# Stick-breaking attention: logits one projection block further back, and half of wout moved ahead of the last suffix sum

### What does this kernel compute?

```python
D_MODEL, SEQ, SB_HEADS, SB_HEAD_DIM, SB_Q_BLOCK = 1024, 256, 16, 64, 128

def stick_breaking_mixer(xn, w_qkv, w_o):
    b, s, _ = xn.shape
    qkv = (xn @ w_qkv).reshape(b, s, 3, SB_HEADS, SB_HEAD_DIM)
    q, k, v = [qkv[:, :, i].transpose(0, 2, 1, 3).astype(jnp.float32) for i in range(3)]
    ...
    def one_block(args):
        qb, start = args
        z = jnp.einsum('bhqd,bhkd->bhqk', qb, k) * scale
        q_pos = start + jnp.arange(SB_Q_BLOCK)
        mask = key_pos[None, :] < q_pos[:, None]
        log_beta = jax.nn.log_sigmoid(z)
        log_1m_beta = jnp.where(mask, jax.nn.log_sigmoid(-z), 0.0)
        suffix = lax.cumsum(log_1m_beta, axis=3, reverse=True) - log_1m_beta
        weights = jnp.where(mask, jnp.exp(log_beta + suffix), 0.0)
        return jnp.einsum('bhqk,bhkd->bhqd', weights, v)
    ...
    return o @ w_o
```

### What does the change do?

In the schedule of layers 0 and 3, the first pair now has query block 1 ahead of its logits, and each further logits stand one projection block later relative to the projections; the two v halves come before logits 6 and 7. Mixes 4 and 5 stand behind the last logits. A new step `wouta` does the first four of eight row tiles of wout for tile 0, between mix 5 and the last suffix sum; `wout` then leaves these out. The two parts of the softplus of the last pair go to another buffer, since mixes 4 and 5 now write where they lay.

```diff
--- before.py
+++ after.py
@@ -215,19 +215,21 @@
             add("tblk", ("sq", 0), 1, 2, which)
             add("scales", layer, 1)
             add("tblk", ("sk", 0), 1, 2, which)
-            add("logits", 0, 0, 0, which)
-            for c in range(1, 7):
-                add("tblk", (("sk", "sq")[c % 2], (c + 1) // 2), 1, 2, which)
-                add("suffix", c - 1, 0, 0, which)
-                if 0 <= c - 2 < 4:
+            for c in range(8):
+                if c < 6:
+                    add("tblk", (("sq", "sk")[c % 2], c // 2 + 1), 1, 2, which)
+                else:
+                    add("nhalf", ("sv", c - 6), 2 * (7 - c), 2, which)
+                if c > 0:
+                    add("suffix", c - 1, 0, 0, which)
+                if 2 <= c < 6:
                     add("mixv", c - 2, 1, 0, which)
                 add("logits", c, 0, 0, which)
-            add("nhalf", ("sv", 0), 2, 2, which)
-            add("suffix", 6, 0, 0, which)
-            add("logits", 7, 0, 0, which)
-            add("nhalf", ("sv", 1), 0, 2, which)
+            for c in (4, 5):
+                add("mixv", c, 1, 0, which)
+            add("wouta", layer + 1, 0, 0, which)
             add("suffix", 7, 0, 0, which)
-            for c in range(4, 8):
+            for c in (6, 7):
                 add("mixv", c, 1, 0, which)
         elif layer == 1:
             for d in ("cc", "cu", "cb"):
@@ -585,7 +587,11 @@
         WX1 = XS[:].rearrange("p a b -> p (a b)")[:, 0:1536].rearrange("p (a b) -> p a b", a=4)
 
         NEGR = OTh[:, 7, P:2 * P]
-        SPH, SPL2 = (x[:, 4:7, :].rearrange("p a b -> p (a b)").rearrange("p (a b) -> p a b", a=2) for x in (OTh, OTl))
+
+        def soft_parts(h):
+            hi, lo = (XTh[:, 0:3, :], XTl[:, 0:3, :]) if h // 2 == 7 else (OTh[:, 4:7, :], OTl[:, 4:7, :])
+            return [x.rearrange("p a b -> p (a b)")[:, 384 * (h % 2):384 * (h % 2) + 384] for x in (hi, lo)]
+
 
         def weights_of(h):
             return (WX0, WX1)[h // 4 % 2][:, h % 4, :]
@@ -1524,7 +1530,7 @@
                         heads_tr(XS, 4, mixed[1])
                     if mixed and j % 2 == 0:
                         done_wait(pe, mixed[0] + j // 2)
-                    for t in range(NT):
+                    for t in range(1 if heads else 0, NT):
                         ins = product(j, t)
                     ins.then_inc(used, 1)
 
@@ -1814,6 +1820,14 @@
                                       xs_(OT, 4 * (kind == "b") + kc), kc == 0, kc == 3)
                     fin(ins, u)
                     nx += kind == "a"
+                elif s.name == "wouta":
+                    pe.wait_ge(h_ready, nh)
+                    pe.wait_ge(logits_free, SBH * s.sb + 14)
+                    for j in range(4):
+                        tile_ready(s.k + j)
+                        done_wait(pe, mixed[j])
+                        for c in range(2):
+                            mm3(ACC[:, c, :], xs_(OT, j, 0, P), w(s.k + j, 512 * c, 512 * c + 512), j == 0, False)
                 elif s.name == "wout":
                     if a == 0:
                         pe.wait_ge(mod_used, len(MODS))
@@ -2000,8 +2014,9 @@
                         pe.wait_ge(logs_ready, nlogs)
                         b, sp = ACC[:, h % 4, :], SPB[:, h % 4, :]
                         mm(b[:, P:S], cst("neg_one"), sp[:, S:S + P], False, True, skip_group_check=True)
-                        mm(b[:, 0:384], NEGR, SPH[:, h % 2, :], False, True, skip_group_check=True)
-                        mm(b[:, 0:384], NEGR, SPL2[:, h % 2, :], False, True, skip_group_check=True)\
+                        hi, lo = soft_parts(h)
+                        mm(b[:, 0:384], NEGR, hi, False, True, skip_group_check=True)
+                        mm(b[:, 0:384], NEGR, lo, False, True, skip_group_check=True)\
                             .then_inc(z_full, 1)
                 elif s.name == "mixv":
                     for x in steps:
@@ -2908,10 +2923,10 @@
                         link(dve.scalar_tensor_tensor(SPB[:, b, :], ACC[:, b, 0:384], 0.0, LN[:, b, :],
                                                       ALU.max, ALU.add))
                         sync()
-                        link(dve.tensor_copy(SPH[:, b % 2, :], SPB[:, b, :]))
+                        hi, lo = soft_parts(2 * a + b % 2)
+                        link(dve.tensor_copy(hi, SPB[:, b, :]))
                         sync()
-                        dve.tensor_tensor(SPL2[:, b % 2, :], SPB[:, b, :], SPH[:, b % 2, :].bitcast(F32),
-                                          ALU.subtract).then_inc(logs_ready, 1)
+                        dve.tensor_tensor(lo, SPB[:, b, :], hi.bitcast(F32), ALU.subtract).then_inc(logs_ready, 1)
                 elif s.name == "mixv":
                     ev_lo(u, OTl[:, a, :], OTh[:, a, :], bank(u)[:, 0:S])
                 elif s.name == "tblk":
```

### What does the profiler show before the change?

One profiled execution on the slowest core, in us unless ns is written; L12 is line 12 of the kernel. 1 busy time (PEld: TensorE's weight loads), 2 busy tenths in 40 slices (PEclk: granted clock), 3 DMA queues, 4 the chain that ended last, 5 costly groups with the idle time before them and its releaser, 6 DMA issues.

```text
span 1894.4 us, 30210 instructions
## 1 busy us (share of the span) xinstructions
PE 1814.0 (96%) x10998; PEld 1575.6 (83%) x10998; DVE 1248.4 (66%) x1690; ACT 1078.9 (57%) x1546; POOL 87.9 (5%) x81
## 2 busy tenths in 40 slices
PE   6999999799999989999989999999999999999998
PEld 3897788688878869799979889988789997978997
DVE  5677666789989956565556665556565556656555
ACT  6555665478778747554453454455554445755443
POOL 2000000100000000100010000010110001000000
PEclk8899999899999989999999999999999999999999
DMA  8655754389989943465555565554355555435552
GB/s 332 141 162 199 250 173 134 111 304 375 365 324 376 356 143 112 134 199 189 188 177 157 167 200 189 188 177 146 126 172 188 181 190 178 132 112 190 188 188 78
DMA packets 104328, 373.67 MB, mean 197 GB/s; under 512 B 12968, under 2 KB 13552, under 8 KB 104226
## 3 DMA queue, kind: packets, MB, share of 16 engines
q1 hardware_dynamic: 101010, 362.29, 56.2%
q0 software_dynamic: 3216, 9.97, 2.2%
HBM read 369.06 MB, written 3.15 MB: 196 GB/s over the span
## 4 chain that ended last, share of the span: by engine, by line
PE 87%; DVE 5%; ACT 5%; issue 2%; DMA 1%; POOL 0%; SPq 0%; DVEq 0%; ACTq 0%; POOLq 0%
PE work L1397 54%; PE acc L1397 31%; ACT s_whi L756 2%; DVE s_wlo L763 2%; PE work L1406 2%; ACT s_xth L955 1%; DMA s_raw<-in_weights 1%; ACT s_xf L1168 1%; DVE s_xtl L2248 0%; DVE s_h L2237 0%; ACT s_arena L931 0%; POOL s_rs L813 0%; DVE s_arena L2480 0%; DVE s_xs L2229 0%; ACT s_xf L1015 0%
## 5 line engine op out<-in xcount | busy, mean ns | idle before, releaser
L763 DVE TENSOR_TENSOR s_wlo<-s_raw,s_whi 128x1024 fp32r<-128x1024 f32 x666 | 802.1, 1227 | 425.7 <-ACT s_whi L756 424.7
L756 ACT CAST s_whi<-s_raw 128x1024 fp32r<-128x1024 f32 x684 | 702.3, 1049 | 474.6 <-PE work L1397 303.5
L1397 PE MATMUL work<-s_xth,s_whi 128*128 128x256 f32 x1696 | 486.9, 287 | 7.1 <-DVE s_wlo L763 5.5
L1397 PE MATMUL work<-s_xtl,s_whi 128*128 128x256 f32 x1696 | 482.6, 285 | 0.0
L1397 PE MATMUL work<-s_xth,s_wlo 128*128 128x256 f32 x1696 | 482.6, 285 | 0.0
L1397 PEld LDWEIGHTS work<-s_xth,s_whi 128*128 128x128 f32 x1696 | 328.1, 193 | 14.2 <-issue 12.2
L1397 PEld LDWEIGHTS work<-s_xtl,s_whi 128*128 128x128 f32 x1696 | 328.3, 194 | 1.3 <-issue 0.2
L1397 PEld LDWEIGHTS work<-s_xth,s_wlo 128*128 128x128 f32 x1696 | 328.1, 193 | 0.0
L1397 PE MATMUL acc<-s_whi,s_oth 128*128 128x512 f32 x768 | 301.4, 392 | 3.1 <-DVE s_otl L2194 3.1
L1397 PE MATMUL acc<-s_wlo,s_oth 128*128 128x512 f32 x768 | 300.0, 391 | 0.0
L1397 PE MATMUL acc<-s_whi,s_otl 128*128 128x512 f32 x768 | 299.6, 390 | 0.0
(11 more groups left out here) (319 smaller groups left out, 1680.0 us busy)
## 6 DMA issues: line engine op xcount, KB each, us to landing
s_raw<-in_weights SPq DMA_DIRECT2D x684, 512.0 KB, 4.3
s_gb<-in_brow POOLq DMA_DIRECT2D x12, 512.0 KB, 5.2
bias_rows<-s_arena POOLq DMA_DIRECT2D x1, 2048.0 KB, 46.8
s_h<-in_x SPq DMA_DIRECT2D x1, 1024.0 KB, 11.1
s_arena<-bias_rows POOLq DMA_DIRECT2D x2, 512.0 KB, 7.7
out<-s_h SPq DMA_DIRECT2D x2, 512.0 KB, 2.8
s_cst<-in_cst SPq DMA_DIRECT2D x1, 900.0 KB
s_arena<-bias_rows POOLq DMA_DIRECT2D x2, 256.0 KB, 5.6
```

The lines of the kernel that those rows point to most:

```text
L756: act.copy(whi[:, k % SPL, :], raw[:, k % RAW, :]).then_inc(hi_made, 1)
L763: eng.tensor_tensor(wlo[:, k % SPL, :], raw[:, k % RAW, :], whi[:, k % SPL, :].bitcast(F32), ALU.subtract)\
L1397: return pe.matmul(o, lhs, rhs, start=start, stop=stop, **kw)
```

### How fast was the old version?

| | |
|---|---|
| Time, median of 3 runs | 1891.1 us (1890.71 to 1891.72) |
| Time of the profiled execution | 1896.13 us, span 1894.4 us |
| PE (TensorE matmul) busy | 1814.0 us, 96% |
| DVE (VectorE) busy | 1248.4 us, 66% |
| ACT (ScalarE) busy | 1078.9 us, 57% |
| Chain that ended last | PE 87%, DVE 5%, ACT 5% |
| Exponentials of the two stages (L1222) | start from 712.7 to 729.8 us (first) up to 1679.3 us |
| Granted TensorE clock, 680 to 800 us | 1.00 of full speed |

### What was predicted before the run?

TensorE was taken as the bound, with only idle time to win: 2.2 + 1.0 - 0.2 = 3.0 us a stage, 6.0 us in all. Forecast 1885.2 us, 8 in 10 between 1883.2 and 1887.6.

### Did it help?

The edit hardly moved the run time (-0.43%).

The changed kernel took 1884.99 us (median of 7 runs, 1882.41 to 1889.45), beside 1891.72 us for the kernel before on the same chip; the ratio is 0.9957 with a 95% interval of 0.9945 to 0.997. The gain lies in the two attention stages, whose waits of TensorE are gone or cut.

The account below looks back on a forecast made before the run.

Parts of the forecast that it names:

- The bound: Whole kernel: TensorE bounds it, 96% of the span busy; no matmul, cast or load is added, so only idle time can be won.
- The first logits: Start of each attention stage: their 1.7 us wait for the eviction of the last key block they read goes.
- The seventh logits: In each attention stage: their 0.5 us wait for the last key block's eviction goes, hidden by a projection block.
- The wait for v: Before the fifth mix in each stage: 1.5 us wait for v's second half shrinks to about 0.5, winning 1.0 us.
- The filler: Before the last suffix sum: two mixes and 24 matmuls keep TensorE busy until about 781.5 us, past the softplus near 779.7.
- The feared ending: Last suffix sum or later wout tiles wait on ScalarE and VectorE some 3 us a stage: 1891 us or slightly above.
- The last mix: End of each attention stage: it comes close behind the last exponential, charged as a new wait of 0.2 us.

### Why was the prediction right?

**The main cause.** In each of the two attention stages TensorE, which sets the time, idled three times in all 3.7 us, and the change put work that was ready into those gaps: the stages shrank by 2.9 and 3.1 us, 6.0 us together, out of 1891. Forecast were 3.0 us a stage and 1885.2 us; measured were 1884.99 and, in a second set of runs, 1885.3 us. That the time came within 0.2 us of the forecast is in part luck: the kernel before had medians of 1891.7 and 1893.0 us beside these two, so the medians fell by 6.7 and 7.7 us, with intervals of 5.7 to 10.4 and 3.6 to 8.7. The lengths of the stages are the sharper proof of the size.

**The bound.** The prediction took it that no work is added and that only TensorE's idle time can be won. The stages ran at a granted clock of 1.00 before and after, with the same 733 matmuls in each. TensorE's idle time in the first fell from 3.8 to 0.5 us and its busy time rose by 0.4, which gives the 2.9.

**The first logits, 1.7 us a stage.** The forecast was that a projection block between a key block and the logits that read it hides the key block's eviction. With the first logits alone put back behind their key block the wait of 1.7 us returned, and the stages were 1.7 and 1.8 us longer. The wait was so long for a 0.68 us eviction because the split of a weight tile, 1.22 us, stood ahead of it on VectorE and took up the first 0.9 us of it.

**The seventh logits, 0.5 us.** The forecast gave it the same mechanism, for the last key block. The list of waits names nothing that ended it, but the timeline of the kernel before bears this out: the eviction ends at 756.50 + 0.68 = 757.18, and the logits start at 757.28.

```profile
756.50 0.68 DVE L2152 SCALAR_TENSOR_TENSOR s_arena<-work,s_junk 128x512 f32<-128x512 f32 x1
757.28 0.92 PE L1397 MATMUL acc<-s_arena 64*128 64x256 f32 x8 [0.51 <-issue]
```

The wait is gone from the trace of the changed kernel. No kernel put it back alone, so this share was read from the traces and not tested by itself.

**The wait for v, 1.5 us down to 0.5.** The last logits, now ahead of the fifth mix, which reads v, were to fill 1.06 us of it. The trace has 0.34 us left. With the early half of wout (the output projection of tile 0) alone, on the old order, that half filled this gap whole and the stages were 1.5 us shorter each, with the 1.7 and 0.5 us still there.

**The filler.** With the last logits moved back, the last suffix sum could come to wait for their softplus, so two mixes and half of tile 0's output projection were put in between. The prediction counted, in the times of the kernel before, that these two mixes and 24 matmuls keep TensorE busy until about 781.5 us, longer than ScalarE and VectorE need for the last softplus, about 779.7. In the trace the softplus was ready 2.1 us ahead of the suffix sum, against 1.8 by that count. How much hangs on this was measured in a kernel with the shifted logits but without the early half of wout: two waits, 2.6 us, before the last suffix sums, then 4 us at a granted clock of 0.62 and 0.53, stages 4.2 us longer than with it, and a kernel at 1894.36 us, level with the 1893.0 of before (ratio 1.0009, interval 0.9996 to 1.0022). So the gain of the shift is kept only by what was moved beside it. The feared ending, the last suffix sum or the later wout tiles waiting behind full ScalarE and VectorE queues, did not come about with the filler in place: the last wout tile was split 1.5 us before its use.

**The sizes that were a little off.** The last mix was charged 0.2 us for its exponential; the two last mixes take 1.75 us instead of 1.45, so it is 0.3. That it waits for the exponential is read from the order of the steps, as the trace names no cause. The v wait was 0.2 us smaller than forecast. The two nearly cancel.

**The gaps and the clock.** The Trainium skill, page "Perfetto Trace Analysis", section "Optimization Strategy", advises to find the gaps between slices on the engine that is optimized, see which semaphore ends them, and make those dependencies start sooner. This case's trace agrees: the list of waits names gaps of 3.7 us a stage, and closing 3.3 of TensorE's 3.8 us of idle time in the stage is what made it 2.9 us shorter, although that engine was 96% busy. After the two waits of 2.0 and 0.65 us in the kernel without the early half of wout, the granted clock fell from 1.00 to 0.62 and 0.53 and returned to 1.00 from 774 us on. The Trainium skill, page "TensorE: Matmul & The Clock Gate", section "What's actually happening", says that TensorE's clock knows two states, 1.2 and 2.4 GHz, and that activity releases the throttle. The trace agrees, as a stretch of the second stage of that kernel has exactly 0.50, the lower level:

```profile
1674.00:1676.00 2.00, 1.34 (x7) 1.03 (x7) 1.77 (x5) 0.61 (x2) 0.00 (x0) 0.75 0.00 0
1676.00:1678.00 2.00, 2.00 (x13) 1.20 (x13) 0.00 (x0) 0.49 (x1) 0.00 (x0) 0.50 0.00 0
1678.00:1680.00 2.00, 2.00 (x15) 1.46 (x13) 0.85 (x2) 0.75 (x2) 0.00 (x0) 0.90 0.04 8
```

### What carries over to other kernels?

Where the bounding engine is nearly full, list its few waits by what ends them, and put a consumer one block of independent work behind its producer: the wait is not the eviction alone, but the eviction plus what stands ahead of it in that engine's queue. Pushing a chain back moves its exposed end too, so look for a piece of the next stage whose inputs and banks are already free (here half of an output projection) and lay it there. When two profiles are compared, take stage lengths between marks in unchanged code; the spans here differed by twice the gain.

### What did the runs show of the hardware that was not expected?

Two short waits cost more than their own length. With 2.0 and 0.65 us of idle time and 0.8 us of matmuls between them, TensorE's granted clock was 0.62 and 0.53 in the next 4 us, about 1.6 us lost on top of 2.6, in both stages. In the kernel before, gaps of 1.7 and 1.5 us, each by itself, left the granted clock at 1.00. No run separates the longer wait alone from the pair.

The granted clock of the first 400 us differs between executions of the same code. The profiled executions of the kernel before and of the one with only the early half of wout had 0.98 from 100 to 200 us and reached the first stage at 690.5 and 690.0 us; the four others (the change twice, without the early half, with the first logits back) had 1.00 and reached it at 684.6 to 686.0. The first two share the old order of the later stages, which this early part does not run. The timed runs speak for chance: the kernel before alone had runs at a mean granted clock of 0.978 (six, 1896.0 us on average) and at 0.981 (nine, 1890.0 us), a difference as large as that of the early parts. Only profiled executions show where in the program it lies, so this is not shown to the end. The sums of the stages, -6.0, +2.5, -3.1 and -2.5 us for the change and the three variants, all lie within the intervals of the timed ratios.
